# Second half of the conditioning product moved from the setup stage into the first block of the mixer

### What does this kernel compute?

```python
cond = silu(c) @ w_ada + b_ada                    # (1024) @ (1024 x 6144), float32
sh1, sc1, gt1, sh2, sc2, gt2 = split(cond, 6)
h = rms_norm(x, g_norm1) * (1 + sc1) + sh1        # x: 1024 tokens x 1024
a_val, a_gate, z = split(h @ w_in + b_in)         # 512, 512, 1024 columns
ya = silu(group_layer_norm(causal_conv31(a_val * sigmoid(a_gate))))
u, v = split(gelu(z)); yb = u * spatial_mix(group_layer_norm(v))
x = x + gt1 * (concat(ya, yb) @ w_out + b_out)    # the mixer
h2 = rms_norm(x, g_norm2) * (1 + sc2) + sh2
x = x + gt2 * peer_ffn(h2)                        # routing, gathers, dense experts
out = rms_norm(x, g_final)
```

### Which lines change?

Setup computes only the first six pieces of `cond` and loads `w_in` behind them. It no longer loads `w_out`. The mixer's DMA program streams the other half of `w_ada` in six parts of 2.1 MB through the two halves of `w_out_sb`. Parts 0 to 3 each hold two row tiles of pieces 0 to 3, parts 4 and 5 hold four row tiles of pieces 4 and 5. Products of up to four pieces go to partitions 0, 32, 64 and 96 of `conv_ps`. Then `w_out` is loaded, then the six rows are stored to `cond_dram`. TensorE and VectorE carry the new work in fixed places of their programs, and both have new waits ahead of the conv moments of block 0.

```diff
@@ setup_block
-    NCH = N_COND * D // BANK
+    NCH = N_COND // 2 * D // BANK
+    NCOLS = 2 * D // BANK
+    k["silu_c"] = silu_c = keep("silu_c", [P, DT])
...
-                if g in W_IN_AFTER:
-                    t = 2 * W_IN_AFTER.index(g)
-                    sp.dma_start(w_in_sb[:, t:t + 2, :], w_in_v[:, t:t + 2, :]).then_inc(w_loaded, 16)
+            for t in range(0, DT, 2):
+                sp.dma_start(w_in_sb[:, t:t + 2, :], w_in_v[:, t:t + 2, :]).then_inc(w_loaded, 16)
+            for i in range(2):
+                sp.wait_ge(cond_stored[i], 16 * NCOLS // 2)
+            sp.dma_start(staged_cond[:, :], cond_dram[0:2 * D].rearrange("(t p) -> t p", p=P)).then_inc(cond_reloaded, 16)
             for g in range(NCH - 2, NCH):
                 store_cond(g)
             for i in range(2):
                 sp.wait_ge(cond_stored[i], 16 * NCH // 2)
-            sp.dma_start(staged_cond[:, :], cond_dram[0:2 * D].rearrange("(t p) -> t p", p=P)).then_inc(cond_reloaded, 16)
             sp.dma_start(gt1[:, :], broadcast(cond_dram[2 * D:3 * D])).then_inc(gt1_loaded, 16)
             sp.wait_ge(w_loaded, 16 * (DT // 2))
...
-            pool.wait_ge(squares_done, NB)
-            pool.wait_ge(ws_transposed, 1 + QT // DT)
-            pool.wait_ge(taps_transposed, 1)
-            w_out_v = w_out[0].rearrange("(t p) n -> p t n", p=P)
-            pool.dma_start(w_out_sb[:, 0:DT // 2, :], w_out_v[:, 0:DT // 2, :]).then_inc(w_out_loaded, 16)
-            pool.wait_ge(cond_done, NCH)
-            pool.dma_start(w_out_sb[:, DT // 2:, :], w_out_v[:, DT // 2:, :]).then_inc(w_out_loaded, 16)
-            pool.wait_ge(w_out_loaded, 2 * 16)
@@ mixer_block
+        conv_flat = conv_ps[:, :, :].rearrange("p g c -> p (g c)")
...
+        FOUR, LAST = 4, 6
+        late_w = [w_out_sb[:, i * HALF:(i + 1) * HALF, :].rearrange("p t n -> p (t n)") for i in range(2)]
+        late_rows = [cc[:, :, :].rearrange("p h c -> p (h c)"), y_conv[:, :]]
+
+        def late_row(g):
+            i, at = g // 4, 32 * (g % 4)
+            return late_rows[i][at:at + 1, :]
+
+        def late_part(i):
+
+            if i < FOUR:
+                return range(2 * i, 2 * i + 2), range(0, 4)
+            return range(4 * (i - FOUR), 4 * (i - FOUR) + 4), range(4, LAST)
+
         @block.sync
         def _(sp):
+            w_ada_v = w_ada[0].rearrange("(t p) n -> p t n", p=P)
+            for i in range(LAST):
+                ts, gs = late_part(i)
+                if i >= 2:
+                    sp.wait_ge(late_used, i - 1)
+                at = 3 * D + gs[0] * BANK
+                sp.dma_start(late_w[i % 2].rearrange("p (t n) -> p t n", t=len(ts)),
+                             w_ada_v[:, ts[0]:ts[-1] + 1, at:at + len(gs) * BANK]).then_inc(late_loaded[i % 2], 16)
+                if i == 1:
+                    for g in range(LAST):
+                        sp.dma_start(late_row(g), b_ada[0:1, 3 * D + g * BANK:3 * D + (g + 1) * BANK]
+                                     ).then_inc(late_bias_loaded, 16)
+            w_out_v = w_out[0].rearrange("(t p) n -> p t n", p=P)
+            for i in range(2):
+                sp.wait_ge(late_used, LAST - 1 + i)
+                sp.dma_start(w_out_sb[:, i * HALF:(i + 1) * HALF, :], w_out_v[:, i * HALF:(i + 1) * HALF, :]
+                             ).then_inc(w_out_loaded[i], 16)
+            for g in range(LAST):
+                sp.wait_ge(late_added, g + 1)
+                sp.dma_start(cond_dram[3 * D + g * BANK:3 * D + (g + 1) * BANK].rearrange("(a n) -> a n", a=1),
+                             late_row(g)).then_inc(late_stored, 16)
...
+            def late_products(i):
+
+                ts, gs = late_part(i)
+                pe.wait_ge(late_loaded[i % 2], 16 * (i // 2 + 1))
+                if i == FOUR:
+                    pe.wait_ge(late_added, 4)
+                w = late_w[i % 2].rearrange("p (t g n) -> p t g n", t=len(ts), g=len(gs))
+                for t in ts:
+                    for g in gs:
+                        at = 32 * (g % 4)
+                        last = pe.matmul(conv_flat[at:at + 1, :], k["silu_c"][:, t:t + 1], w[:, t - ts[0], g - gs[0], :],
+                                         start=(t == 0), stop=(t == DT - 1))
+                last.then_inc(late_used, 1)
...
             turn_x(0)
             project_in(0, early=True)
+            for i in range(2):
+                late_products(i)
             mix(0)
             turn_x(1)
+            for i in range(2, FOUR):
+                late_products(i)
             project_in(1, early=True)
+            for i in range(FOUR, LAST):
+                late_products(i)
+            for i in range(2):
+                pe.wait_ge(w_out_loaded[i], 16)
+            pe.wait_ge(late_added, LAST)
             turn_conv(0)
...
+            def add_late(g):
+
+                if g in (0, 4):
+                    dve.wait_ge(late_used, FOUR if g == 0 else LAST)
+                    dve.wait_ge(late_bias_loaded, 16 * LAST)
+                at = 32 * (g % 4)
+                dve.tensor_tensor(late_row(g), conv_flat[at:at + 1, :], late_row(g), ALU.add).then_inc(late_added, 1)
+
...
             conv(0)
             gate_mixed(0)
+            for g in range(4):
+                add_late(g)
             take_a(1)
             take_z(1)
+            for g in range(4, LAST):
+                add_late(g)
+            dve.wait_ge(late_stored, 16 * LAST)
             conv_moments(0)
```

More of the change, by code:

```diff
@@ L150, in build @@
                                      w_in, b_in, conv_w, conv_b, g_conv_ln, b_conv_ln, g_v_ln, b_v_ln,
-                                     w_spatial, b_spatial, w_out, b_out, sub_keys)
-                mixer_block(nc, consts, w_proj, ident, eps, ss2, experts, gates, x1_dram, w_query, w_q_loaded)
+                                     w_spatial, b_spatial, b_out, sub_keys)
+                mixer_block(nc, consts, w_proj, ident, eps, ss2, experts, gates, x1_dram, cond_dram, w_query,
+                            w_q_loaded, w_ada, b_ada, w_out)
             ring = Ring(carried, nc, expert_u[0], expert_v[0])
@@ L176, in setup_block @@
 def setup_block(nc, mix, ident, eps, keysT, w_proj, cond_dram, x, c, w_ada, b_ada, g_norm1, w_in, b_in, conv_w, conv_b,
-                g_conv_ln, b_conv_ln, g_v_ln, b_v_ln, w_spatial, b_spatial, w_out, b_out, sub_keys):
+                g_conv_ln, b_conv_ln, g_v_ln, b_v_ln, w_spatial, b_spatial, b_out, sub_keys):
     k = {}
@@ L212, in setup_block @@
         silu_tanh = sb("silu_tanh", [P, DT])
-        silu_c = sb("silu_c", [P, DT])
         cond_row = sb("cond_row", [1, 2, BANK])
@@ L241, in setup_block @@
         w_loaded = sem("w_loaded")
-        w_out_loaded = sem("w_out_loaded")
         cols_transposed = sem("cols_transposed")
@@ L279, in store_cond @@
                              cond_row[:, g % 2, :]).then_inc(cond_stored[g % 2], 16)
-            W_IN_AFTER = (7, 9, 10, 11)
             for g in range(NCH):
@@ L410, in setup_block, with mixer_block @@
     return k
-def mixer_block(nc, k, w_in_sb, ident, eps, ss2, experts, gates, x1_dram, w_query, w_q_loaded):
+def mixer_block(nc, k, w_in_sb, ident, eps, ss2, experts, gates, x1_dram, cond_dram, w_query, w_q_loaded, w_ada,
+                b_ada, w_out):
     K1, K2 = 8, 99
@@ L494, in mixer_block @@
         x1_stored = sem("x1_stored")
+        late_loaded = [sem(f"late_loaded{i}") for i in range(2)]
+        late_used = sem("late_used")
+        late_bias_loaded = sem("late_bias_loaded")
+        late_added = sem("late_added")
+        late_stored = sem("late_stored")
+        w_out_loaded = [sem(f"w_out_loaded{i}") for i in range(2)]
         chain1 = sem("chain1")
```

### What did one profiled run look like?

The page is one execution under the profiler, slowest core; times in us unless marked ns, Lnnn a source line. Parts: engine busy times, 40 slices in busy tenths (PEclk is TensorE's granted clock), DMA queues, the critical chain, the costliest instruction groups (busy, mean ns, idle before and its releaser), DMA issues. The chain is left out here.

```text
span 3141.1 us, 36284 instructions
## 1 busy us (share of the span) xinstructions
PE 2525.0 (80%) x10823; PEld 1494.0 (48%) x10823; DVE 2296.4 (73%) x5560; ACT 616.3 (20%) x1137; POOL 1852.5 (59%) x1833
## 2 busy tenths in 40 slices
PE   6779898575666757365728999999999999999994
PEld 1256565264444445143414555555555555555552
DVE  0079899557889888899946677676767767766766
ACT  1022222212222212143411111111111111111113
POOL 0067776305575766676645666666666666666661
PEclk9889999787878878687868999999999999999997
DMA  9600001236898999799998999999999999999993
GB/s 342 248 1 0 0 0 74 90 91 241 297 353 307 350 303 356 288 365 414 390 412 318 407 370 410 373 410 369 411 388 392 410 370 410 373 410 370 410 405 149
DMA packets 290822, 948.47 MB, mean 302 GB/s; under 512 B 29741, under 2 KB 67169, under 8 KB 288152
## 3 DMA queue, kind: packets, MB, share of 16 engines
q0 software_dynamic: 185376, 675.36, 55.5%
q1 hardware_dynamic: 105336, 271.75, 22.8%
HBM read 904.25 MB, written 42.75 MB: 301 GB/s over the span
## 5 line engine op out<-in xcount | busy, mean ns | idle before, releaser
L855 POOL DMA_INDIRECT slots<-in_expert_v,wanted x640 | 814.1, 1272 | 320.6 <-issue 175.5
L855 POOL DMA_INDIRECT slots<-in_expert_u,wanted x640 | 694.9, 1086 | 481.5 <-issue 178.4
L863 DVE CUSTOM_DVE_ANT_0 slots<-slots,h 128x1024 f32<-128x1024 f32 x640 | 748.5, 1221 | 78.3 <-DMA slots<-in_expert_u,wanted 59.2
L1821 PE MATMUL s_dense_ps<-early,uT 128*128 128x384 f32 x2048 | 683.9, 487 | 0.0
L1830 PE MATMUL y_dense_ps<-early,coef_dense 128*128 128x512 f32 x1536 | 680.6, 592 | 1.5 <-DVE coef_dense L1885 1.5
L898 DVE SCALAR_TENSOR_TENSOR y_all<-slots,coef_d,y_all 128x1024 f32<-128x1024 f32 x384 | 495.3, 1290 | 29.9 <-DVE coef_dense L1885 13.3
L1821 PEld LDWEIGHTS s_dense_ps<-early,uT 128*128 128x128 f32 x2048 | 380.3, 191 | 239.0 <-issue 2.6
L1830 PEld LDWEIGHTS y_dense_ps<-early,coef_dense 128*128 128x128 f32 x1536 | 281.9, 190 | 308.9 <-issue 306.1
L1007 PE MATMUL y_ps<-slots,diag 128*32 128x512 f32 x1024 | 168.1, 793 | 194.2 <-DMA slots<-in_expert_v,wanted 169.6
L1779 ACT COPY uT<-uT_ps 128x512 f32<-128x512 f32 x256 | 149.3, 583 | 674.4 <-PE uT_ps L1813 674.4
L1885 DVE TENSOR_TENSOR coef_dense<-act_sb,g_tile 128x384 f32<-128x384 f32 x128 | 73.8, 577 | 249.5 <-ACT act_sb L1789 249.5
(11 more groups left out here) (203 smaller groups left out, 2283.6 us busy)
## 6 DMA issues: line engine op xcount, KB each, us to landing
early<-in_expert_u SPq DMA_DIRECT2D x128, 512.0 KB, 8.9
early<-in_expert_v SPq DMA_DIRECT2D x128, 512.0 KB, 7.2
g_tile<-table_scratch SPq DMA_DIRECT2D x64, 384.0 KB, 9.8
w_ada_sb<-in_w_ada SPq DMA_DIRECT2D x8, 2048.0 KB, 13.8
table_scratch<-early SPq DMA_DIRECT2D x2, 6144.0 KB, 19.9
table_scratch<-part SPq DMA_DIRECT2D x2, 6144.0 KB, 20.4
slots<-in_expert_u,wanted POOLq DMA_INDIRECT x640, 9.2
slots<-in_expert_v,wanted POOLq DMA_INDIRECT x640, 9.4
```

The costliest lines, as they stand in the source:

```text
L855: pool.indirect_dma_start(self.slots[:, j, :], None, table, bass.IndirectOffsetOnAxis(ap=self.wanted[:, p, j:j + 1], axis=0)).then_inc(sel ...
L863: dve.tensor_tensor_reduce(out=slot, in0=slot, in1=h, scale=1.0, scalar=0.0, op0=ALU.mult, op1=ALU.add, accum_out=dots[:, j:j + 1]).then_i ...
L1821: ins = pe.matmul(s_ps[:, :], uT[:, s % 2, t, :], hT[:, t, :], start=(t == 0), stop=(t == DT - 1))
```

### How fast was the old version?

| | us |
|---|---|
| median of three runs | 3137.99 (3134.72 to 3138.4) |
| the profiled execution | 3142.82 |
| its span | 3141.1 |

### What was expected?

Transfers were taken to bound setup, VectorE and its chain the mixer. Setup saves 41 us, the chain loses 6 + 7 + 10 - 3 = 20, net 21 us gained: 3117.0 us, between 3103.0 and 3132.0.

### Faster or slower?

New time over old: 0.9905, so faster.

The changed kernel took 3107.68 us (median of 4 runs, 3105.3 to 3110.67), the kernel before, measured again beside it, 3136.35 us. The ratio is 0.9905 with a 95% interval of 0.9892 to 0.9917: 28.7 us or 0.9% faster. The profiled execution took 3107.41 us, its span is 3105.7 us.

A forecast was written before the change was run, and what follows sets the result against it.

The forecast's parts named there:

- Setup is a transfer stage, in the mixer the DMA engines idle: Setup and mixer: all sixteen DMA engines are busy in setup at about 0.4 MB per us and carry nothing in the mixer.
- 16.8 MB at 0.4 MB per us are 42 us, taken as 41: Setup: half of w_ada (12.6 MB) and w_out (4.2 MB) leave; the mixer begins near 97 us in place of 138.08.
- The tail from the last product to the mixer stays as it is: Setup's end: the stretch from the last product over the stored row and the gt1 load keeps its length.
- Nothing behind can make it up: Mixer behind the first block: VectorE is the full engine, so the 20 us delay of its chain stays.
- Four column tiles overlap, 3.6 us a part: Mixer, late products on TensorE: sixteen records over four tiles take 3.6 us a part, against 7.03 us in one partition.
- The rival: Late products: no overlap between tiles, 7 us a part, 40 us given back, setup gives 37, 3141 us; chance of slower 0.04.
- Some 8 us of the first four parts are hidden, and the input projection of block 1 ends 6 us later: Mixer's first block, TensorE: waits hide some 8 us of four parts; block 1's input projection ends about 6 us later.
- Two parts (7 us) and w_out (9 to 10 us) ahead of the moments, 3 us of slack: Behind block 1's projection: two parts take 7 us, w_out and small stores land 9 to 10 us later, slack 3 us.

### Why was the prediction right, and which terms were off?

The main cause of the 28.7 us: the setup stage ended 46.2 us earlier (91.89 in place of 138.08 us), because 16.8 MB of transfers and half of the conditioning products, two loads that had run nearly even, left it together. The first block of the mixer took only 15.7 us of this back, because products that go to different column tiles (groups of 32 output partitions) overlap. With all of them in one tile it took 32.9 us back, and the kernel ran 3127.7 us in place of 3107.68.

- *Setup is a transfer stage, in the mixer the DMA engines idle.* The idle engines were right: a share of 0.00 between 140 and 200 us. Of setup it was half of the truth. With seven eighths of the late products cut from the kernel before, the last piece still landed at 117.0 us (117.6 before) and the mixer began only 6.3 us earlier. But with 11 MB of loads cut and all products kept, it began 7.4 us earlier and no more, so the products stood close behind, which the prediction did not say.
- *16.8 MB at 0.4 MB per us are 42 us, taken as 41.* The direction was right, the size too small: 46.2 us, or 0.36 MB per us. The prediction took the rate of a full stretch (401 GB/s from 80 to 100 us). Over all of setup 46.4 MB (the DMA view up to 300 us, nearly all of it setup's) in 138.1 us make 0.34, by which 16.8 MB are 50 us; the last product did end 50.2 us earlier. With the products close behind the transfers, this agreement may be chance.
- *The tail from the last product to the mixer stays as it is.* This failed: it grew from 12.1 to 16.1 us, since by the trace the 8 KB that it waits for landed behind the 8.4 MB of w_in. The miss is small, and it hid 4 us of the miss in the rate.
- *Nothing behind can make it up.* Right up to routing: -30.5 us at the first conv moments, -29.9 at routing's first copy of its turned input. With the late half left out altogether the kernel took 3094.28 us beside 3138.53, so a gain in setup carries to the end.
- *Four column tiles overlap, 3.6 us a part.* The overlap was right, the price mis-sized. Four-tile parts took 1.8 us (one took 2.1), two-tile parts 3.5. The estimate came from a row of routing in which four tiles and sixteen records took 3.62 us, and the granted clock there was near the lower of its two levels, 1.2 GHz. The same products later in the same trace, at full clock, took 1.92 us. The stretches show the clock of either row:

```profile
1376.79 1.92 PE L1007 MATMUL y_ps<-slots,diag 128*32 128x512 f32 x16
```

```profile
core 0: us, PE busy (x) PEld busy (x) DVE busy (x) ACT busy (x) POOL busy (x), PEclk, DMA share, GB/s
826.82:830.44 3.62, 3.62 (x17) 0.72 (x17) 3.55 (x25) 0.00 (x0) 2.71 (x4) 0.52 1.04 423
1376.79:1378.71 1.92, 1.92 (x18) 0.48 (x17) 1.92 (x9) 1.08 (x1) 1.61 (x2) 1.00 1.03 418
```

- *The rival: no overlap, 7 us a part, and the kernel loses time at 3141 us.* With all products in one tile a part did take 6.9 us, and the kernel took 3127.7 us beside 3138.53. So the rival would have left 11 us of gain, not a loss: it counted 40 us given back and 37 saved, and the run had 32.9 and 45.4. The Trainium skill says in "TensorEngine Tiling (Array Packing)", Key Properties, that different tiles can run weight loads and matmuls in parallel, and in Theoretical Speedup that a dimension of 32 or less gives up to 4 times. The trace agrees: 13.89 us against 3.61 for two parts is 3.8 times.
- *Some 8 us of the first four parts are hidden, and the input projection of block 1 ends 6 us later.* This term was mis-sized too: it ended 1.3 us later. It began 3.5 us later, behind 7.6 us of products, so some 4 us were hidden and not 8. But its first group of products took 7.41 us in place of 9.56. The first row below is from the kernel before. The stretches show the granted clock over this group, before and after.

```profile
187.46 9.56 PE L624 MATMUL gates_ps<-hT,w_proj 128*128 128x128 f32 x64 [1.60 <-ACT hT L560]
```

```profile
core 0: us, PE busy (x) PEld busy (x) DVE busy (x) ACT busy (x) POOL busy (x), PEclk, DMA share, GB/s
186.00:196.50 10.50, 9.04 (x61) 9.04 (x62) 10.50 (x18) 4.09 (x9) 10.42 (x18) 0.71 0.01 2
```

```profile
145.00:152.00 7.00, 7.00 (x64) 7.00 (x64) 7.00 (x13) 0.00 (x0) 5.67 (x8) 1.00 1.01 372
```

Before, TensorE had waited 7.08 us and 1.60 us shortly ahead of this group. The late products fill part of that time, and the projection behind them runs at full clock, 2.4 GHz, from its first product. With the late work left out the same group took 9.62 us again. The Trainium skill says in "TensorE: Matmul & The Clock Gate", Part 1, that the clock is 1.2 or 2.4 GHz by how busy the engine has been recently, which the rows agree with.

- *Two parts (7 us) and w_out (9 to 10 us) ahead of the moments, 3 us of slack.* Right: 7.03 us, a wait of 9.68 us, and 2.9 us of slack used up. With the wait for w_out put behind the conv transposes, and the small stores between w_out's halves, 6.4 us of this came back. The transposes themselves took 1.09 us in place of 0.60, which makes up the rest of the 15.7.

The sum was 41 - 20 = 21 us; measured were 46.2 - 15.7 = 30.5 us at the conv moments and 28.7 us in the medians. The saving was put too low and the giving back too high, so both misses went to the same side, and the time, 3107.68, lies in the lower part of the range given. The path was the right one: a shorter setup, then a wait of VectorE behind the late products and w_out. Four of its terms were off: the rate, the tail, the price of a four-tile part, and what is hidden.

### What carries over to other kernels?

Work that only a later stage needs can leave a prologue that is full of transfers, but look at which engine stands next in line: here cutting seven eighths of either the loads or the products gave 6 to 7 us, and moving both, with w_out, gave 46. Before a matmul's duration is taken from another stage as a price, read the granted clock over that row: here 3.62 us at 0.52 stood for work that took 1.92 us at 1.00. Look also at small loads that the next stage waits for: asked for behind a large one, here one lengthened the tail by 4 us. Another order was not tried. A buffer lent to moved work must be filled again, and if that refill is waited for in program order ahead of its first use, it is exposed, here for 9.68 us. Put the wait at the use.

### What did the runs show of the hardware that was not expected?

- Products of different column tiles do not have to alternate in the program. With the loops swapped, so that four records in a row go to one tile, a part with four tiles took 1.92 us, the same as in a run of the same part interleaved (1.90 us), and matmuls started four at a time in each 0.43 us. With eight in a row and two tiles, two parts took 8.75 us in place of 7.03. The Trainium skill says in "TensorE: Matmul & The Clock Gate", The mechanism, that matmuls keep strict program order in start and end. The times of this run speak against that between tiles: in strict order each of the sixteen records but four would wait a step of 0.43 us for its own tile, an estimate of over 5 us for the part. The rows do not name the tile of a record, so the order of starts is inferred. The measured 1.92 us decide here.
- One-column products that fill a wait can make the work behind them faster: 7.41 us in place of 9.56 for the same 64 records, at a granted clock of 1.00 in place of 0.71.
- An 8 KB load asked for right behind 8.4 MB landed 20.4 us later. In the kernel before, with w_in loaded well ahead of it, it took 5.1 us.
